# Dot products of gathered rows made in pairs on VectorE and summed on ScalarE, in the expert stage of a hybrid encoder layer

## The diff under test

Of each eight u rows the first six are taken as three pairs. VectorE multiplies two neighbouring slots of the ring by the tokens, 2048 elements in one tensor_tensor, in place. ScalarE then copies each of the two rows onto itself with its accumulator on, which writes the row's sum to its dot product; only after that is the slot free for GpSimd's next gather. The other two rows of eight stay as they were. ScalarE's sums stand in its program between its other instructions, at places that follow VectorE's order (before each Gelu, before whi, and after whi for the rest of the step); VectorE's own parts of a step are rounded to even numbers. What waits for a slot, for the end of a block of u rows or for the tokens now waits for the semaphores of both ways.

```diff
@@ -1632,6 +1632,24 @@
         want = 8 * (n // GS * GS) + (12, 24, 28, 32)[n % GS]
         gone_by.append(min(want, (last // SLOTS + 1) * SLOTS))
 
+    def paired(i):
+
+        return i % (2 * SLOTS) < SLOTS and i % 8 < 6
+
+    summed_by = [0]
+    for i in range(GATHERS):
+        summed_by.append(summed_by[-1] + paired(i))
+
+    def used_by(i):
+
+        return i - summed_by[i]
+
+    def parts(n):
+
+        first = gone_by[n - 1] if n else 0
+        more = gone_by[n] - first
+        return [first + more * tenths // 10 // 2 * 2 for tenths in (0, 2, 4, 6, 7 if n >= GS and n % GS < 2 else 10)]
+
     def w_slot(n):
         r, p = n % GS, n // GS % 2
         return 2 * r + p if r < 2 else 2 + r
@@ -1661,7 +1679,7 @@
         act_ps, gelu_done, v_ps, v_taken = sem("x_ap"), sem("x_gelu"), sem("x_vp"), sem("x_vt")
         h2_in, wgelu_done, wgt_ready, kept = sem("x_h2"), sem("x_wg"), sem("x_wr"), sem("x_kept")
         landed = [sem(f"x_l{i}") for i in range(RING)]
-        used = sem("x_used")
+        used, pair_made, summed = sem("x_used"), sem("x_pair"), sem("x_sum")
         block = ctx.enter_context(nc.Block())
 
         @block.sync
@@ -1683,12 +1701,13 @@
 
             def load_h2(gb):
                 if gb:
-                    sp.wait_ge(used, 2 * SLOTS * (gb - 1) + SLOTS)
+                    sp.wait_ge(used, used_by(2 * SLOTS * (gb - 1) + SLOTS))
+                    sp.wait_ge(pair_made, summed_by[2 * SLOTS * (gb - 1) + SLOTS] // 2)
                 sp.dma_start(h2, h2_d[TD + gb * P:TD + (gb + 1) * P, :].rearrange("t (k p) -> t k p", p=P)
                              ).then_inc(h2_in, 16)
 
             def keep(gb):
-                sp.wait_ge(used, 2 * SLOTS * (gb + 1))
+                sp.wait_ge(used, used_by(2 * SLOTS * (gb + 1)))
                 sp.dma_start(gath_d[gb * P:(gb + 1) * P, :], acc[:, ND - 2, :]).then_inc(kept, 16)
 
             load_u(0)
@@ -1720,8 +1739,10 @@
             for i in range(GATHERS):
                 gb, k = divmod(i, 2 * SLOTS)
                 r = i % RING
-                if i >= RING:
-                    pool.wait_ge(used, i - RING + 1)
+                if i >= RING and paired(i - RING):
+                    pool.wait_ge(summed, summed_by[i - RING + 1])
+                elif i >= RING:
+                    pool.wait_ge(used, used_by(i - RING + 1))
                 table = a["expert_u"][0] if k < SLOTS else a["expert_v"][0]
                 pool.indirect_dma_start(ring[:, r, :], None, table,
                                         bass.IndirectOffsetOnAxis(experts[:, gb, k % SLOTS:k % SLOTS + 1], 0)
@@ -1790,8 +1811,17 @@
                     act.wait_ge(v_ps, NR * g)
                 act.activation(vhi[:, q, :], vf[:, n % 2, :], ACT.Copy).then_inc(v_hi, 1)
 
+            def sums(lo, hi):
+
+                for i in range(lo, hi):
+                    if paired(i):
+                        act.wait_ge(pair_made, summed_by[i] // 2 + 1)
+                        row, k = ring[:, i % RING, :], i % (2 * SLOTS)
+                        act.activation(row, row, ACT.Copy, accum_out=dots[:, k:k + 1]).then_inc(summed, 1)
+
             def weights(gb):
-                act.wait_ge(used, 2 * SLOTS * gb + SLOTS)
+                act.wait_ge(used, used_by(2 * SLOTS * gb + SLOTS))
+                act.wait_ge(summed, summed_by[2 * SLOTS * gb + SLOTS])
                 act.activation(wgt[:, :], dots[:, :], ACT.Gelu).then_inc(wgelu_done, 1)
 
             act.activation(hT[0][:, :, 0:HT], h2T[:, :, 0:HT], ACT.Copy).then_inc(hi_done, 1)
@@ -1800,22 +1830,26 @@
             done = 0
             for n in range(NK):
                 g, s = divmod(n, GS)
+                cut = parts(n)
                 if n + 1 < NK:
                     split_u(n + 1)
                 for d in VPREP[s]:
                     if n + d >= 0:
                         split_v(n + d)
                 for c in range(2):
+                    sums(cut[c], cut[c + 1])
                     act.wait_ge(act_ps, 2 * n + c + 1)
                     if n >= 2:
                         act.wait_ge(w_lo, n - 1)
                     act.activation(w[:, n % 2, c * HT:(c + 1) * HT], aps[c][:, :], ACT.Gelu).then_inc(gelu_done, 1)
+                sums(cut[2], cut[3])
                 act.wait_ge(w_mul, 2 * n + 2)
                 old = g - 1 if s < 2 else g
                 if old > 0:
                     act.wait_ge(v_ps, NR * old)
                 act.activation(whi[:, w_slot(n), :], w[:, n % 2, :], ACT.Copy).then_inc(w_hi, 1)
                 gone = gone_by[n]
+                sums(cut[3], gone)
                 for gb in range(NG):
                     if done < 2 * SLOTS * gb + SLOTS <= gone:
                         weights(gb)
@@ -1830,6 +1864,8 @@
 
                 for i in range(at[0], max(at[0], upto)):
                     at[0] = i + 1
+                    if paired(i) and i % 2:
+                        continue
                     gb, k = divmod(i, 2 * SLOTS)
                     r = i % RING
                     if k == 0:
@@ -1841,6 +1877,12 @@
                         if gb:
                             dve.wait_ge(kept, 16 * gb)
                     dve.wait_ge(landed[r], 16 * (i // RING + 1))
+                    if paired(i):
+                        dve.wait_ge(landed[r + 1], 16 * (i // RING + 1))
+                        u = ring[:, r:r + 2, :].rearrange("t a (k p) -> t a k p", p=P)
+                        dve.tensor_tensor(u, u, h2.unsqueeze(1).broadcast_to([P, 2, KC, P]), ALU.mult
+                                          ).then_inc(pair_made, 1)
+                        continue
                     if k < SLOTS:
                         u = ring[:, r, :].rearrange("t (k p) -> t k p", p=P)
                         dve.tensor_tensor_reduce(u, u, h2, 1.0, 0.0, ALU.mult, ALU.add,
@@ -1851,7 +1893,7 @@
                     if k == SLOTS:
                         dve.tensor_scalar(dst, src, wk, None, ALU.mult).then_inc(used, 1)
                     else:
-                        dve.wait_ge(used, i)
+                        dve.wait_ge(used, used_by(i))
                         dve.scalar_tensor_tensor(dst, src, wk, dst, ALU.mult, ALU.add).then_inc(used, 1)
 
             def split_u(n):
@@ -1904,7 +1946,7 @@
                 first, more = at[0], gone_by[n] - at[0]
 
                 def part(tenths):
-                    gathers(first + more * tenths // 10)
+                    gathers(gone_by[n] if tenths == 10 else first + more * tenths // 10 // 2 * 2)
 
                 part(2)
                 if n + 1 < NK:
@@ -1930,7 +1972,7 @@
             gathers(GATHERS)
             for u in range(NR):
                 take(GROUPS - 1, u)
-            dve.wait_ge(used, GATHERS)
+            dve.wait_ge(used, used_by(GATHERS))
             dve.wait_ge(v_taken, NR * GROUPS)
```

## The computation

```python
def block(xt):                                   # 128 tokens
    ...                                          # product keys: 8 heads x 16 experts a token
    u = jnp.take(expert_u, eidx, axis=0)
    act = jax.nn.gelu(jnp.einsum("phkd,pd->phk", u, xt).astype(F32), approximate=False)
    vv = jnp.take(expert_v, eidx, axis=0)
    return jnp.einsum("phk,phkd->pd", (g * act).astype(xt.dtype), vv)
```

## Baseline

| | |
|---|---|
| median of three runs | 3464.5 us |
| the profiled execution's span, first to last instruction | 3463.2 us |
| TensorE busy | 3083.7 us (89%) |
| VectorE busy | 2933.5 us (85%) |
| ScalarE busy | 1039.1 us (30%) |
| GpSimd busy | 1870.8 us (54%) |
| from 2400 to 2800 us of the span: TensorE, VectorE, ScalarE busy | 385.26, 388.12, 94.57 us |
| from 2800 to 3200 us: the same | 384.15, 389.10, 97.78 us |
| dot products (L1846) | 512 of 1217 ns |
| weighted additions (L1855) | 508 of 1281 ns |

### Profiler output for the unedited kernel

One profiled execution on the slowest core, in us unless ns is written; L12 is line 12 of the kernel. 1 busy time (PEld: TensorE's weight loads), 2 busy tenths in 40 slices (PEclk: granted clock), 3 DMA queues, 4 the chain that ended last, 5 costly groups with the idle time before them and its releaser, 6 DMA issues. The chain is left out here.

```text
span 3463.2 us, 48933 instructions
## 1 busy us (share of the span) xinstructions
PE 3083.7 (89%) x17637; PEld 2704.9 (78%) x17637; DVE 2933.5 (85%) x6501; ACT 1039.1 (30%) x2134; POOL 1870.8 (54%) x1733
## 2 busy tenths in 40 slices
PE   8999999888889898379999999999999999999991
PEld 5478888755889898379888888888888888898880
DVE  5555567657499999799999999999999999999977
ACT  2122222131177777522222222222222212222210
POOL 0000000000099999677777777777777677777740
PEclk8999999989999999689999999999999999999995
DMA  5332231273324434699999999999999999999964
GB/s 210 126 49 50 50 89 51 66 264 114 122 58 104 92 74 98 169 361 385 390 373 374 378 386 396 378 374 364 393 392 393 372 372 372 396 388 384 368 245 158
DMA packets 430620, 881.21 MB, mean 254 GB/s; under 512 B 196214, under 2 KB 218102, under 8 KB 428970
## 3 DMA queue, kind: packets, MB, share of 16 engines
q0 software_dynamic: 153264, 555.98, 42.0%
q1 hardware_dynamic: 277114, 322.10, 29.0%
HBM read 810.17 MB, written 67.80 MB: 254 GB/s over the span
## 5 line engine op out<-in xcount | busy, mean ns | idle before, releaser
L1726 POOL DMA_INDIRECT arena<-in_expert_u,experts x512 | 704.7, 1376 | 252.2 <-issue 128.3
L1726 POOL DMA_INDIRECT arena<-in_expert_v,experts x512 | 686.8, 1341 | 266.3 <-DVE arena L1855 134.9
L1855 DVE SCALAR_TENSOR_TENSOR arena<-arena,wgt 128x1024 f32<-128x1024 f32 x508 | 650.8, 1281 | 26.9 <-DMA arena<-in_expert_v,experts 3.2
L1846 DVE CUSTOM_DVE_ANT_1 arena<-arena,h2T 128x1024 f32<-128x1024 f32 x512 | 608.7, 1217 | 23.9 <-DMA arena<-in_expert_u,experts 23.1
L1479 POOL TENSOR_SCALAR hotJ<-cst,pickT 128x128 f32<-128x128 f32 x640 | 441.6, 707 | 126.3 <-ACT pickT L1452 94.6
L1742 PE MATMUL a<-h2T_hi,uhi 128*128 128x320 f32 x2048 | 345.5, 311 | 56.6 <-DVE ulo L1861 56.5
L1764 PE MATMUL v<-vhi,whi 128*128 128x512 f32 x768 | 307.3, 400 | 74.7 <-DVE vlo L1869 69.3
L1742 PEld LDWEIGHTS a<-h2T_hi,uhi 128*128 128x128 f32 x2048 | 315.6, 189 | 63.2 <-DVE ulo L1861 58.3
L1742 PE MATMUL a<-h2T_lo,uhi 128*128 128x320 f32 x2048 | 344.5, 311 | 0.0
L1742 PE MATMUL a<-h2T_hi,ulo 128*128 128x320 f32 x2048 | 342.7, 309 | 0.0
L1742 PEld LDWEIGHTS a<-h2T_lo,uhi 128*128 128x128 f32 x2048 | 313.6, 189 | 0.0
(11 more groups left out here) (315 smaller groups left out, 5980.0 us busy)
## 6 DMA issues: line engine op xcount, KB each, us to landing
ub<-in_expert_uT SPq DMA_DIRECT2D x128, 512.0 KB, 7.1
arena<-in_expert_v SPq DMA_DIRECT2D x128, 512.0 KB, 8.1
weight_d<-arena SPq DMA_DIRECT2D x10, 4096.0 KB, 20.9
arena<-weight_d SPq DMA_DIRECT2D x128, 320.0 KB, 6.4
wa<-in_w_ada SPq DMA_DIRECT2D x8, 2048.0 KB
W<-in_w_heads SPq DMA_DIRECT2D x8, 2048.0 KB, 15.2
wa_o<-in_w_ada SPq DMA_DIRECT2D x4, 2048.0 KB
wq<-in_w_pq SPq DMA_DIRECT2D x4, 2048.0 KB, 19.7
```

The costliest lines, as they stand in the source:

```text
L1726: pool.indirect_dma_start(ring[:, r, :], None, table, bass.IndirectOffsetOnAxis(experts[:, gb, k % SLOTS:k % SLOTS + 1], 0)).then_inc(land ...
L1846: dve.tensor_tensor_reduce(u, u, h2, 1.0, 0.0, ALU.mult, ALU.add, dots[:, k:k + 1]).then_inc(used, 1)
L1855: dve.scalar_tensor_tensor(dst, src, wk, dst, ALU.mult, ALU.add).then_inc(used, 1)
```

## Forecast, written ahead of the run

The prediction took VectorE's chain, with TensorE nearly full, to bound the expert stage. Late sums cost 48 us over 16 groups with u rows, less some 5 to 10 us given back by pairs: 3504 us, range 3468 to 3550.

## Timing with the edit

Slower: a run takes 4.2% more time than it did.

The kernel went from 3464.3 to 3605.9 us (medians of four runs each, 3605.17 to 3608.2 after): ratio 1.0417, 95% interval [1.0405, 1.0429]. That is 142 us slower, three and a half times the 40 us forecast, and above the range, whose upper end was 3550.

The account below looks back on a forecast made before the run.

Parts of the forecast that it names:

- VectorE sets the time where u rows are gathered: Expert stage, 2400 to 3200 us: VectorE busy 97%, TensorE 96%; in a group's last two steps VectorE's chain sets the time.
- A pair saves 0.09 us, 17 us in all: VectorE's dot products of u rows: one joined multiplication saves some 0.09 us; 192 pairs, 17 us at most.
- Sums ahead of uhi and whi: Steps of the third kind: ScalarE's sums delay uhi and whi, VectorE idles; about 3 us in each of 16 groups, 48 us.
- Groups with v rows stay as they are: Expert stage, groups that gather v rows: no change in time claimed.
- The strongest way to the other side: ScalarE's sums finish in time through unseen slack in VectorE's queue, 17 us are kept: 3448 us; chance of faster 0.10.

## Review

### Why the forecast was right in direction and far too small

The main cause, the largest of three parts of the 142 us: VectorE's instruction of 2048 elements holds up GpSimd's gathers, 55 to 65 us. With two multiplications of 1024 elements in its place, and all else as in the change, the kernel took 3550.9 us in place of 3605.9; with ScalarE's sums left out in both, 3493.7 in place of 3558.7. Next come ScalarE's sums, 47 us (3605.9 against 3558.7 without them), or 57 with short instructions (3550.9 against 3493.7); the last 30 us remain with neither.

- **VectorE sets the time where u rows are gathered, so late VectorE work shows in the end: right, but not the whole, and here is the step that failed.** The forecast took VectorE and TensorE for the two full engines and had no term for GpSimd's gathers. Before the change a u gather took GpSimd 1374 ns in the second of the four blocks, and 0.30 us went by before the next could start, 1.67 us together; 32 in a group make 53.6 us of the group's 58. It was a third engine near its limit:

```profile
L1726 POOL DMA_INDIRECT arena<-in_expert_u,experts x122 | 167.6, 1374 | 49.3 <-issue 31.4 <-DVE dots L1846 17.2 <-DVE arena L1855 0.7
```

With pairs of 2048 elements and no sums a gather took 1653 ns in that block, 1.95 us with the 0.30: 62.5 us a group, more than the 58 that the whole group took before. GpSimd then had 3.9 us of waits for slots in 251 us, and VectorE waited for rows instead.

- **A pair saves 0.09 us, 17 us in all: the size was right, the worth was not.** A pair ran from 2042.65 to 2044.85, 2.20 us against 2.29. No run showed a gain: even without sums and with short instructions the kernel was 30 us slower than before, and with pairs of 2048 elements and no sums 97.

- **Sums ahead of uhi and whi cost about 3 us in each group with u rows, 48 us: the waits had the size forecast, but removing them gave little back.** VectorE waited 2.7 us a group for uhi and 0.35 for whi in the second block. But with uhi moved ahead of the sums the kernel took 3593.2 us, only 13 less, as vhi was then the late one. That the sums as a whole cost 47 to 57 us is near the 48 forecast by accident: about 24 of it is another term, left out of the forecast. A slot isn't free until ScalarE has summed the row; with slots freed by the multiplication alone the kernel took 3581.8 us. The other 23 us stay as long as ScalarE makes sums at all (3581.8 against 3558.7 without them), and 21.5 when uhi is made first as well (3580.2). In those two runs the sums read and write other tiles than in the change, so the split is an approximate one.

- **Groups with v rows stay as they are: nearly right.** The last block's v rows took 239.1 us before and 240.4 after, those of the first three 2 to 4 us longer each, 11 us in all; their gathers took 1341 and 1357 ns.

- **The strongest way to the other side, ScalarE's sums done in time and the 17 us kept, didn't come about.** Without any sums the kernel was already 2.7% slower.

- **What stays open.** The last 30 us (3493.7 against 3464.0 with short instructions and no sums; 22 to 40 by the interval of the ratio). The run differs from the kernel before in that rows are awaited and freed in pairs, that the multiplication has no accumulator to read out, and that VectorE's parts of a step are rounded to even numbers, in groups with v rows too. Waits for u rows were 33.1 us against 14.2 in three of four blocks; that points to the pairs, and it wasn't isolated. It can't be the whole: 10 of the 27 us between the two profiled spans lie in the stretches with v rows. TensorE's granted clock averaged 0.95 in the second block's u rows and 0.99 before, between its levels of 1.2 and 2.4 GHz. It stood idle some 30 us there against 7 before, and its busy time rose by 12 us with 1253 matmuls recorded against 1231; how much of the 142 us is this, the runs don't separate.

### What to carry to other kernels

Where GpSimd gathers beside a busy VectorE, cost the gathers as an engine's work of its own: start-to-start time times number, against the length of the stage. There, joining VectorE's instructions into longer ones to save their fixed part, here 0.09 us a pair, can cost more than it saves, because each gather waits for the end of the one it meets. And when a second engine finishes the work on a buffer, the buffer comes free at that engine's pace and place in its program: follow that wait back to the loads before counting on its idle time.

### What the runs showed of the hardware that was not expected

- A gather (indirect DMA issued by GpSimd) took 0.94 us at best, and up to 3.0 us when it began inside a 2048-element multiplication of two SBUF operands; it ended 0.89 us after VectorE's instruction. In one block without sums 34 of 127 gathers took over 2 us; in the same block before the change, where such an instruction has at most 1024 elements, none of 128 did.
- ScalarE's copy of 1024 floats with its accumulator took 1051 ns, and reading the accumulator 186 ns as a record of its own; two rows began 1.06 us apart (at 2044.96 and 2046.02).
